# MoE token slots kept per token tile and expert: two expert pairs gathered and combined at a time, and four more one-time homes for streamed weights

## What was changed

Each expert gets 32 slots for each of the two token tiles, in place of 64 slots for both together. So one window still has 64 rows for each expert, but a gather matmul takes its tokens from one tile alone and yields the 32-slot groups of four experts (two pairs) at once, and a combination matmul for one token tile takes the rows of four experts of that tile alone. For this, the output rows of the down product are regrouped while they are copied from PSUM: four copies of 32 rows in place of one of 128, two on ScalarE and two on VectorE, into one tile for each token tile. The combination runs in every second back(j). In the first window, the copies of the gathered columns are split between ScalarE and VectorE. The first addition to the accumulator also does the scaling of the residual. The accumulator and the two tiles of output rows are thus free until later, and four units of each layer's first expert pair are loaded into them, once per layer, beyond the eleven places. The two loads of the next layer-norm rows are issued by SyncE behind the last expert unit, and no longer by ScalarE early in the stage. An expert with more than 32 tokens in one tile goes to the loop behind the stage.

```diff
@@ -52,16 +52,18 @@
 PAIR_COUNT = N_EXPERTS // 2
 FRONT_UNITS, BACK_UNITS = 4 * CHUNK_UNITS, 2 * WO_CHUNKS
 MOE = IN_UNITS + WO_UNITS
-CAP = 64
-SIDE = 64
+CAP = 32
+SLOTS = 32
+SIDE = TILES * SLOTS
 WIN = 2 * SIDE
-OVER_STEPS = 2
+DOUBLES = PAIR_COUNT // 2
+OVER_STEPS = TILES
 WINDOWS = N_EXPERTS * OVER_STEPS
 
 N_AT, M_AT = 0, WINDOWS
 MOST_AT = 2 * WINDOWS
 COUNTS = MOST_AT + 1
-MOST_OVERS = DEPTH * (2 * SEQ // (CAP + 1) + 2 * SEQ // (CAP + P + 1))
+MOST_OVERS = DEPTH * (2 * SEQ // (CAP + 1))
...
@@ -84,6 +86,9 @@
 EXTRA = 3
 RYT_UNITS = 4
 PLACES = RING + EXTRA
+SBA_HOME, HEAP_HOME = PLACES, PLACES + 1
+YT_HOMES = (PLACES + 2, PLACES + 3)
+HOMES = PLACES + 4
 
 
 def places():
@@ -91,28 +96,45 @@
 
     turn = [(2 + i) % RING for i in range(RING)]
     later = list(range(RING, PLACES)) + turn
-    home = [turn[u % RING] for u in range(MOE)] + [later[i % PLACES] for i in range(LAYER_UNITS - MOE)]
-    ends = {p: max(u for u in range(LAYER_UNITS) if home[u] == p) for p in range(PLACES)}
+    first = [*later[:EXTRA], turn[0], SBA_HOME, turn[1], HEAP_HOME, *turn[2:], *YT_HOMES]
+    home = [turn[u % RING] for u in range(MOE)] + first
+    home += [later[i % PLACES] for i in range(LAYER_UNITS - len(home))]
+    ends = {p: max(u for u in range(LAYER_UNITS) if home[u] == p) for p in range(HOMES)}
     before, nth, seen = [], [], {}
     for u, p in enumerate(home):
         last = seen.get(p, (ends[p] - LAYER_UNITS, 0))
         before.append(last[0])
         nth.append(last[1] + 1)
         seen[p] = (u, last[1] + 1)
-    return home, before, nth, [seen[p][1] for p in range(PLACES)]
+    return home, before, nth, [seen[p][1] for p in range(HOMES)]
 
 
 HOME, BEFORE, NTH, USES = places()
-CREDIT = 1 - min(BEFORE)
-
-
-PER_WINDOW = 4
-GATE_FILLS = (2 * PER_WINDOW, 3 * PER_WINDOW)
-X_FILLS = (PAIR_COUNT + 1) * PER_WINDOW
-
-
-def first_fill(j):
-    return j * PER_WINDOW if j < 2 else (j + 1) * PER_WINDOW
+CREDIT = 1 - min(BEFORE[u] for u in range(LAYER_UNITS) if HOME[u] < PLACES)
+
+
+QUARTERS = KT // 4
+PER_DOUBLE = TILES * QUARTERS
+GATE_FILLS = (PER_DOUBLE, PER_DOUBLE + DOUBLES // 2)
+X_FILLS = DOUBLES * PER_DOUBLE + DOUBLES // 2
+DVE_FILLS = QUARTERS
+
+
+
+    return m * PER_DOUBLE + (GATE_FILLS[1] - GATE_FILLS[0] if m else 0)
+
+
+def fill_of(n):
+
+
+    n -= GATE_FILLS[1] - GATE_FILLS[0] if n >= GATE_FILLS[1] else 0
+    return n // PER_DOUBLE, n % PER_DOUBLE // TILES, n % TILES
+
+
+def filled_by_dve(n):
+    return n < PER_DOUBLE and n % TILES == 1
 
 
...
         acc = yT[:, :, :].rearrange("p k s -> p (k s)").rearrange("p (t n) -> p t n", t=TILES)
-        hotw = sba[:, :, :].rearrange("p h n -> p (h n)")[:, 0:D_MODEL].rearrange("p (t s) -> p t s", t=TILES)
-        yb = sba[:, :, :].rearrange("p h n -> p (h n)")[:, 0:D_MODEL]
-        gT = heap[:, 0:D_MODEL].rearrange("p (j s) -> p j s", j=PAIR_COUNT)
+        kvup_flat = kvup[:, :, :].rearrange("p r n -> p (r n)")
+        hotw = kvup_flat[:, D_MODEL:D_MODEL + D_MODEL // 2].rearrange("p (t s) -> p t s", t=TILES)
+        ys = [sba[:, :, :].rearrange("p h n -> p (h n)")[:, 0:D_MODEL], heap[:, 0:D_MODEL]]
+        yb = ys[0]
         ra_flat = ra[:, :, :].rearrange("p h n -> p (h n)")
...
@@ -453,7 +479,11 @@
                 return ring[:, p, :]
             if p < RING + 2:
                 return proj[:, (2 + p - RING) * D_MODEL:(3 + p - RING) * D_MODEL]
-            return kvup[:, :, :].rearrange("p r n -> p (r n)")[:, 0:D_MODEL]
+            if p in (SBA_HOME, HEAP_HOME):
+                return ys[p - SBA_HOME]
+            if p in YT_HOMES:
+                return acc[:, p - YT_HOMES[0], :]
+            return kvup_flat[:, 0:D_MODEL]
 
         def w_slice(u, kk, n=NW):
 
...
 
+        def slots(t):
+
+
+            return xT[:, :, :].rearrange("p k (a t s) -> p k a t s", a=4, t=TILES)[:, :, :, t, :]
+
+        def filled_x(n):
+            return x_bank(n)[:, :].rearrange("p (k a s) -> p k a s", k=4, a=4)
+
+        def y_parts(j, c, side):
+
+
+            for t in range(TILES):
+                to, of = (2 * (j % 2) + side) * SLOTS, side * SIDE + t * SLOTS
+                yield ys[t][to:to + SLOTS, c * NW:(c + 1) * NW], y_bank[c % 2][of:of + SLOTS, :]
+
         def x_bank(n):
             return pb[(3, 0)[n % 2]]
 
         def wait_copied(eng, l, n):
-            eng.wait_ge(xw_act, l * X_FILLS + n + 1)
+            if filled_by_dve(n):
+                eng.wait_ge(xw_dve, l * DVE_FILLS + n // TILES + 1)
+            else:
+                eng.wait_ge(xw_act, l * (X_FILLS - DVE_FILLS) + (n // TILES + 1 if n < PER_DOUBLE else n + 1 - DVE_FILLS))
+
+        def wait_y(eng, l, n):
+
+            eng.wait_ge(y_act, l * (PAIR_COUNT * WO_CHUNKS) + n + 1)
+            eng.wait_ge(y_dve, l * (PAIR_COUNT * WO_CHUNKS) + n + 1)
 
...
@@ -495,7 +548,9 @@
                 g = 0
 
                 def unit(src, u, n=KU * NW):
-                    if HOME[u] >= RING and NTH[u] == 1:
+                    if HOME[u] in YT_HOMES:
+                        sp.wait_ge(slots_free, freed(l, IN_UNITS + WO_UNITS - 1))
+                    elif HOME[u] >= RING and NTH[u] == 1:
                         sp.wait_ge(slots_free, freed(l, IN_UNITS + RYT_UNITS))
                     elif u % RING == 0:
                         wait_apart(sp, slots_free, freed(l, BEFORE[u]))
@@ -537,6 +592,9 @@
                     load_front(j)
                     load_back(j - 1)
                 load_back(PAIR_COUNT - 1)
+                sp.wait_ge(scaled, l * (2 * TILES) + 2 * TILES)
+                sp.dma_start(ln_g, in_g[bass.ds(l + 1, 1)].broadcast_to([P, D_MODEL])).then_inc(lnp_in, 16)
+                sp.dma_start(ln_b, in_b[bass.ds(l + 1, 1)].broadcast_to([P, D_MODEL])).then_inc(lnp_in, 16)
 
 
...
@@ -785,23 +840,23 @@
 
                     for c in range(WO_CHUNKS):
                         act.wait_ge(slots_free, freed(l, UNIT_AT["back", j] + 2 * c + 1))
-                        act.activation(yb[:, c * NW:(c + 1) * NW], y_bank[c % 2][:, :], ACT.Copy).then_inc(y_copied, 1)
-                        if c % 2 == 1 and j + 2 < PAIR_COUNT:
-                            for f in (c - 1, c):
-                                copy_fill(first_fill(j + 2) + f)
-
-                for n in range(PER_WINDOW):
+                        for to, of in y_parts(j, c, 0):
+                            last = act.activation(to, of, ACT.Copy)
+                        last.then_inc(y_act, 1)
+                        if c % 2 == 1 and j % 2 == 0 and j + 2 < PAIR_COUNT:
+                            for i in range(PER_DOUBLE // 2):
+                                copy_fill(first_fill(j // 2 + 1) + (c // 2) * (PER_DOUBLE // 2) + i)
+
+                for n in range(0, PER_DOUBLE, TILES):
                     copy_fill(n)
                 front(0)
-                act.wait_ge(xw_act, l * X_FILLS + PER_WINDOW)
+                wait_copied(act, l, PER_DOUBLE - 2)
+                wait_copied(act, l, PER_DOUBLE - 1)
                 wait_xt(act, l, 1, 0, XT_FILLS - 1)
                 act.dma_start(ln_col[:, :, :], ln_cols[bass.ds(l + 1, 1)].rearrange("a p i k -> p (a i) k")).then_inc(
                     cols_in, 16)
-                for n in range(PER_WINDOW, GATE_FILLS[1]):
+                for n in range(*GATE_FILLS):
                     copy_fill(n)
-                act.wait_ge(scaled, l * (2 * TILES) + 2 * TILES)
-                act.dma_start(ln_g, in_g[bass.ds(l + 1, 1)].broadcast_to([P, D_MODEL])).then_inc(lnp_in, 16)
-                act.dma_start(ln_b, in_b[bass.ds(l + 1, 1)].broadcast_to([P, D_MODEL])).then_inc(lnp_in, 16)
                 for j in range(1, PAIR_COUNT):
                     turn(j - 1)
                     front(j)
...
-                        pe.wait_ge(hot_ready, l * 3 + j + 1)
-                    if n == PER_WINDOW:
+                    m, f, t = fill_of(n)
+                    if n == 0:
+                        pe.wait_ge(hot_ready, l * 3 + 1)
+                    if n == first_fill(1):
+                        pe.wait_ge(hot_ready, l * 3 + 2)
                         pe.wait_ge(scaled, l * (2 * TILES) + 2 * TILES)
                     for i in range(4):
                         k = f * 4 + i
-                        for t in range(TILES):
-                            last = mm(x[:, i * WIN:(i + 1) * WIN], xs[:, t, k * P:(k + 1) * P],
-                                      hot[:, t, j * WIN:(j + 1) * WIN], start=(t == 0), stop=(t == TILES - 1))
+                        last = mm(x[:, i * P:(i + 1) * P], xs[:, t, k * P:(k + 1) * P], hot[:, t, m * P:(m + 1) * P],
+                                  start=True, stop=True)
                     last.then_inc(xw_filled, 1)
 
                 def front(j):
...
@@ -1098,20 +1149,23 @@
                     u = UNIT_AT["front", j]
                     if j:
                         pe.wait_ge(h_ready, l * PAIR_COUNT + j)
-                        wait_copied(pe, l, first_fill(j) + PER_WINDOW - 1)
+                        if j % 2 == 0:
```

(164 more changed lines are left out.)

23 lines of the change are left out of this document (11 added, 12 removed).

## What the kernel has to compute

```python
for l in range(DEPTH):                      # DEPTH = 2
    proj = einsum('bsd,dn->bsn', x, w_in[l])
    ...                                     # stick-breaking, retention and indexer-sparse heads
    mix = einsum('bsm,md->bsd', concatenate([y_sb, y_ret, y_dsa]), w_o[l])
    x = layer_norm(ALPHA * x + mix, ln1_g[l], ln1_b[l])
    # grouped_moe: softmax router, best group of 4, top 2 experts in it, gates renormalised
    hg = einsum('bsd,edf->bsef', x, w_gate[l])     # w_gate, w_up: 16 x 2048 x 512
    hu = einsum('bsd,edf->bsef', x, w_up[l])
    act = silu(hg) * hu * gates[..., None]
    ffn = einsum('bsef,efd->bsd', act, w_down[l])  # 16 x 512 x 2048
    x = layer_norm(ALPHA * x + ffn, ln2_g[l], ln2_b[l])
```

## The kernel as it stood

| | before |
|---|---|
| median of 3 executions | 2056.76 us (2056.33 to 2059.39) |
| the profiled execution | 2056.75 us, span 2054.4 us |
| TensorE matmul busy | 1938.2 us, 94% of the span |
| TensorE weight load busy | 923.8 us, 45% |
| VectorE, ScalarE, GpSimd busy | 419.4 us, 279.1 us, 110.7 us |
| moved by DMA | 555.16 MB, mean 270 GB/s |
| mean granted TensorE clock | 0.982 of full |

### Its profile

One profiled execution on the slowest core, in us unless ns is written; L12 is line 12 of the kernel. 1 busy time (PEld: TensorE's weight loads), 2 busy tenths in 40 slices (PEclk: granted clock), 3 DMA queues, 4 the chain that ended last, 5 costly groups with the idle time before them and its releaser, 6 DMA issues.

```text
span 2054.4 us, 21009 instructions
## 1 busy us (share of the span) xinstructions
PE 1938.2 (94%) x7744; PEld 923.8 (45%) x7745; DVE 419.4 (20%) x843; ACT 279.1 (14%) x549; POOL 110.7 (5%) x63
## 2 busy tenths in 40 slices
PE   7999999999899999999899999999998999999995
PEld 3545554544444443343354555544444434444331
DVE  0141100312411111212301411003124112112125
ACT  2111250100211110000111113301001101111000
POOL 3000003000210000000030000030003000000000
PEclk9999999999899999999999999999999999999998
DMA  9543333355499999999864333333646999999994
GB/s 343 181 135 117 126 114 126 121 186 194 186 421 421 421 421 421 421 420 421 326 226 144 129 119 122 123 123 123 238 154 244 422 420 421 421 421 421 421 421 174
DMA packets 78032, 555.16 MB, mean 270 GB/s; under 512 B 9536, under 2 KB 9920, under 8 KB 11488
## 3 DMA queue, kind: packets, MB, share of 16 engines
q1 hardware_dynamic: 74304, 538.08, 66.2%
q10 hardware_dynamic: 3136, 11.97, 1.5%
q0 software_dynamic: 480, 3.63, 0.4%
HBM read 551.55 MB, written 2.10 MB: 269 GB/s over the span
## 4 chain that ended last, share of the span: by engine, by line
issue 91%; POOL 5%; PE 2%; DMA 1%; DVE 1%; POOLq 0%; SPq 0%; DVEq 0%
POOL xs L595 2%; POOL xs L596 2%; PE pp L868 1%; DMA ring<-in_w_in 1%; POOL proj L618 0%; POOL yT L614 0%; PE pb L856 0%; POOL yT L615 0%; POOL yT L616 0%; DVE xs L1645 0%; DVE xs L1643 0%; DVE xs L1283 0%; POOL rstd L628 0%; SPq L493 0%; POOLq L589 0%
## 5 line engine op out<-in xcount | busy, mean ns | idle before, releaser
L868 PE MATMUL pp<-ring,xT 128*128 128x512 f32 (+1 forms) x1536 | 657.0, 584 | 7.6 <-DMA ring<-in_w_in 7.1
L868 PEld LDWEIGHTS pp<-ring,xT 128*128 128x128 f32 x1536 | 289.1, 191 | 329.0 <-issue 308.4
L1121 PE MATMUL pp<-ring,xT 128*64 128x512 f32 x1488 | 371.8, 593 | 3.3 <-DMA ring<-in_w_up 3.3
L1121 PEld LDWEIGHTS pp<-ring,xT 128*64 128x64 f32 x1488 | 119.7, 137 | 214.2 <-issue 212.4
L1166 PE MATMUL pb<-ring,ra 128*64 128x512 f32 x720 | 181.5, 601 | 21.9 <-DMA ring<-in_w_down 20.5
L881 PE MATMUL pp<-ring,yT 128*128 128x512 f32 x384 | 167.4, 597 | 9.3 <-ACT yT L733 6.7
L1568 DVE TENSOR_TENSOR yT<-yT,pp 128x512 f32<-128x512 f32 x128 | 87.6, 687 | 374.3 <-PE pp L1153 374.3
L1091 PEld LDWEIGHTS pb<-proj,xs 128*128 128x128 f32 x1024 | 119.6, 196 | 26.2 <-issue 24.3
L1121 PE MATMUL pp<-proj,xT 128*64 128x512 f32 x368 | 128.1, 594 | 0.0
L1091 PE MATMUL pb<-proj,xs 128*128 128x128 f32 x1024 | 125.7, 282 | 1.7 <-DVE proj L1516 1.7
L881 PEld LDWEIGHTS pp<-ring,yT 128*128 128x128 f32 x384 | 73.3, 192 | 100.9 <-issue 97.8
(11 more groups left out here) (225 smaller groups left out, 1171.3 us busy)
## 6 DMA issues: line engine op xcount, KB each, us to landing
ring<-in_w_up SPq DMA_DIRECT2D x96, 1024.0 KB, 13.3
ring<-in_w_gate SPq DMA_DIRECT2D x90, 1024.0 KB, 21.0
ring<-in_w_down SPq DMA_DIRECT2D x90, 1024.0 KB, 18.2
ring<-in_w_in SPq DMA_DIRECT2D x88, 1024.0 KB, 4.8
ring<-in_w_o SPq DMA_DIRECT2D x32, 1024.0 KB, 4.8
proj<-in_w_gate SPq DMA_DIRECT2D x26, 1024.0 KB, 20.9
proj<-in_w_down SPq DMA_DIRECT2D x26, 1024.0 KB, 16.7
proj<-in_w_up SPq DMA_DIRECT2D x20, 1024.0 KB, 13.5
```

The costliest lines, as they stand in the source:

```text
L868: last = mm(pp[2 * (c % 2) + t][:, 0:w], xT[:, k, t * P:(t + 1) * P], w_slice(u, kk, w), start=(k == 0), stop=(k == KT - 1))
L1121: last = mm(bank[rows, :], x[:, k, rows], w_slice(u + side, kk), start=(k == 0), stop=(k == KT - 1))
```

## Timing with the edit

About level: a run takes 0.32% less time than it did.

| | before | after |
|---|---|---|
| median | 2056.55 us (2053.91 to 2059.39, 6 executions) | 2050.11 us (2047.22 to 2053.17, 6 executions) |
| ratio | | 0.9968, 95% interval 0.9955 to 0.9981 |
| span of the profiled execution | 2054.4 us | 2046.9 us |
| TensorE matmul busy | 1938.2 us | 1842.6 us |
| VectorE, ScalarE busy | 419.4, 279.1 us | 493.1, 308.7 us |

The kernel became faster by 6.4 us, about a quarter of the 24 us that were forecast. TensorE lost 95.6 us of busy time, and most of that is not in the total.

The account below looks back on a forecast made before the run. The prediction took DMA to bound the MoE stage. Per layer it added 10 us for early units and 5 for layer-norm rows, less 3 of costs: 2 x (10 + 5 - 3) = 24 us, giving 2033 us, range 2023 to 2046.

Parts of the forecast that it names:

- DMA sets the pace: MoE stage: DMA saturated at 421 GB/s, 59.8 us for a pair's 24 units, against about 58 us of TensorE work.
- Halving the gather and the combination: TensorE in the MoE stage: saves some 7.5 us a pair, 120 us over both layers, none counted in the total.
- The two layer-norm rows: Transfers of 1 MB each leave the saturated stretch and land behind the last weights, beneath the tail: 5 us a layer.
- the overflow loop: Strongest opposite case: an expert with over 32 tokens in a tile costs about 70 us, some 2100 us; slower 0.09.
- end almost with DMA: End of the MoE stage: DMA at 328 GB/s from 2015 us, then nothing, so DMA time won shortens the total.
- four units of weights loaded during routing into one-time homes: DMA's gap during routing takes four more units: 4 x 2.49 = 10 us won a layer.
- a later first unit: Start of the MoE stage: four small gathers and waiting for copies before the first unit is freed, about 2.5 us lost a layer.
- a longer tail: After the last weights: the split copies lengthen the tail by about 0.5 us.

## Review

### Why the prediction was right in direction and wrong in size

The forecast was 2033 us (24 us faster), with a range of 2023 to 2046; measured were 2050.11 us (6.4 us faster), so 17.6 us are missing.

**What held.** DMA sets the pace in the middle of the expert stage: 421 GB/s before and after, while TensorE's busy time falls from 45.7 to 41.5 us of 50. Halving the gather and the combination, put at 120 us of TensorE's work, bought nothing there, as said; its matmul busy time fell by 95.6 us in all. The two layer-norm rows, moved out of that stretch, were put at 5 us a layer and seem about right: in the kernel whose counting of tokens is moved behind the first pair's hidden rows and that has no early homes for weights, the first layer's expert stage ends at 1013.1 us in place of 1018.4, 5.3 us earlier. No run moved the rows alone. No expert went to the overflow loop: HBM reads are 551.55 MB before and after. The stage does not end almost with DMA, as the forecast had it: in the kernel before, DMA moved 26 GB/s from 2020 to 2025 us and next to nothing in the 10 us behind, and the last matmul ended at 2032.19 us.

**The step that failed.** The prediction took DMA's lead as kept once won: four units of weights loaded during routing into one-time homes, 4 x 2.49 = 10 us a layer, 20 in all. Measured were 3.5 us in all (2053.39 us without the four homes, a ratio of 0.9985 in place of 0.9968, with intervals that overlap). So this term alone is some 16.5 of the 17.6 us that are missing. All the others together were forecast at 4 us, and the kernel without the homes is 3.1 us faster than the kernel before. DMA keeps its lead only while TensorE frees places; from the second pair of experts on there are eleven. Behind the gate and up products of the first pair TensorE had nothing to do for 5.3 us and freed nothing, its granted clock was 0.66 in the 5 us behind, and DMA nearly stopped: 7.6 us of transfers in the first layer, and much the same in the second, where DMA moved 26, 0 and 52 GB/s from 1595 to 1602.5 us. Without the homes the same pause, 5.37 us, costs nothing that shows: DMA has no lead to lose and goes on at 421, 424 and 383 GB/s from 580 to 595 us, and with the pause removed as well the time is 2053.81 us.

**The main cause** of the pause, and so of the missing time, is an order of work on VectorE that the change made. In the first window of gathered tokens VectorE now copies half of the columns, and these copies stand ahead of the counting of each expert's tokens. So the counting begins at 559 us instead of 545, inside GpSimd's layer-norm scaling (553.9 to 573.0 us), and three of its operations on 16 or 32 columns take 4.3 to 4.5 us in place of 0.18, each until a GpSimd operation ends. The hidden rows of the first pair stand behind it on VectorE, and TensorE waits for them. The kernel before had the counting done in time, and 7.4 us of gathering for TensorE in that place; the change took away both, but the missing gather alone leaves a wait of only 0.74 us. For with the counting moved behind those hidden rows and nothing else changed, TensorE waits 0.74 us, DMA goes on at 349 GB/s or more from 580 us, and the kernel takes 2037.81 us, 12.3 us less (13 us by the ratios, 0.9904 in place of 0.9968). With GpSimd held back instead, the same instructions take 0.18 us again, and the kernel takes 2036.69 us. With the stop gone the homes are worth 15.4 us of the 20 (against 2053.81 us without them). What keeps them from 20 is open; in that kernel DMA still moves only 359 and 283 GB/s from 560 to 570 us, and 424 and 425 without the homes. The prediction counted VectorE's new copies as a later first unit and a longer tail, and did not look at what they push back on VectorE, which is busy for only 20% of the span in the kernel before.

The Trainium skill ("SBUF — State Buffer", "Who interferes with whom") has this rule: a VectorE operation in a two-port mode, which copies and tensor_scalar can enter, or with two inputs in SBUF beside a reading GpSimd operation, and a GpSimd operation exclude each other for a whole instruction. The trace agrees: copies and tensor_scalar of 0.18 us take up to 4.46, the product of two SBUF tiles takes 4.14 us beside GpSimd and 1.22 alone, while the memset of 0.11 us and the reciprocal of 3.35 us (in the kernel before it runs beside GpSimd) are as long beside GpSimd as without it.

**A second loss** lies between the layers, which the sum passed over: it added what each layer wins. TensorE's idle time there rose from 6.80 to 12.11 us, 5.3 us. How much of it is in the total is not shown: the terms other than the homes came out near their forecast with this loss among them, so something else offset it. It is not the weight transfers that now run earlier: with them held as before the idle time is 12.31 us. It is TensorE's code. At the end of a layer TensorE jumps over the overflow loop. That jump took 0.49 us in the kernel before, 5.93 us in the kernel after, and 5.8 to 6.2 us in the five others that have no padding. The block of 16 KB behind it is fetched 7.4 us ahead of the last matmul's end in the kernel before and 2.4 us behind it in the kernel after, whose program is about 700 instructions shorter in each layer and so ends elsewhere in a block. With 167 semaphore increments more, which move that end by as many instructions, the block came 7.1 us ahead of the end, the jump took 0.47 us, and the idle time was 7.27 us. The rest of the idle time is the jump back to the start of the layer's code, 6.8 to 7.9 us in all eight kernels, which in the kernel before ended within 0.1 us of VectorE's normalisation. The total stayed (2052.04 us), as the increments themselves lengthen the idle time ahead of each layer's last down products by 3.3 us; so the trace shows the 4.8 us (12.11 less 7.27), and no total does.

The Trainium skill ("Runtime: NRT & Kernel Launch", "Instruction fetch mechanics") says that a taken branch whose target isn't in the current window of two pages forces a fetch before execution goes on. The runs agree with it: about 415 instructions are jumped over, from about instruction 75 (before) and 40 (with the increments) of a block of 256 the target is in the next block, from about 130 it is not. These positions are estimates, counted back in the program from what TensorE ran when the packets started.

**Smaller terms.** The 2.5 us for a later first unit were too many: DMA moved 172 GB/s in place of 203 from 545 to 550 us, 0.4 us of transfers. But from 560 to 570 us, with all places full, it moved 348 and 363 GB/s in place of 421 and 419, another 1.6 us. From the last matmul to the end of the span the time is 22 us in both kernels, so the 0.5 us for a longer tail do not show.

### What to carry to other kernels

A prefetch lead lasts only while the consumer frees places: before counting early loads as won, look at the first moment when TensorE waits for another engine, and ask how many places are left then. When work is taken from an engine or moved onto one, read the chain that its neighbour runs in that place, and which small operations come to lie beside GpSimd's. And add up layers only after looking at what releases the first instruction of the next one; where the timeline names nothing, the branch records of the engine can.

### What the runs showed of the hardware

- VectorE's copy and tensor_scalar between SBUF tiles, 128x16 or 128x32 float32, took 0.18 us alone and 4.32 to 4.46 us when issued during a GpSimd tensor_tensor on 128x2048, ending within 0.1 us of it. The product of two SBUF tiles (128x1024) took 1.22 and 4.14 us. Memset, reciprocal and a copy of 128x32 from PSUM (0.18 us at 555.10 us) were not held.
- A jump over some 415 instructions of TensorE at the end of a layer took 5.8 to 6.2 us between the layers in six kernels where a packet of code starts during it, and 0.47 and 0.49 us in two where the last packet started over 5 us ahead of it. The idle time between the layers was 12.1 to 13.2 us and 6.8 to 7.3 us.
- The jump back to the start of the layer's code took 6.8 to 7.9 us in all eight kernels, with two packets of code starting during it.
- 21 semaphore increments in a row on TensorE's queue lengthened its idle time by 3.3 us; they start 0.15 us apart.
